# Recurrent head outputs with tokens in partitions: 32-column products in column quarters, a norm by rows, and a turn

## The diff under test

`outputs` now makes the queries' 32 columns the stationary side and moves the 128 columns of the state, so that tokens lie in partitions; each of a tile's four chunks writes its own 32 partitions. The heads share a bank for each tile. The squares are summed by ScalarE along the row, the root and reciprocal are taken on 128 x 4 values for a pair of heads, VectorE scales, and TensorE turns the pair back (`turned_outputs`) before the gate. The second pair's turn is put between the two halves of the product with `w_out`. The order in `MIXER` changes with it, and the constant matrix `ONE` goes.

```diff
-MIXER = [("keys", 0), ("cc", 0), ("keys", 1), ("ch", 0), ("rows", 0), ("cb", 0), ("osq", 0), ("keys", 2), ("sq", 0),
-         ("sq", 1), ("on", 0), ("cc", 1), ("cn", 0), ("cn", 1), ("rows", 1), ("ch", 1), ("osq", 1), ("keys", 3),
-         ("cb", 1), ("on", 1), ("rows", 2), ("osq", 2), ("sq", 2), ("sq", 3), ("rows", 3), ("cn", 2), ("cn", 3),
-         ("on", 2), ("osq", 3), ("on", 3)]
+MIXER = [("keys", 0), ("cc", 0), ("keys", 1), ("ch", 0), ("rows", 0), ("cb", 0), ("keys", 2), ("sq", 0),
+         ("sq", 1), ("rows", 1), ("cc", 1), ("osq", 0), ("cn", 0), ("cn", 1), ("ch", 1), ("keys", 3), ("od", 0),
+         ("cb", 1), ("on", 0), ("sq", 2), ("sq", 3), ("rows", 2), ("cn", 2), ("cn", 3), ("rows", 3), ("osq", 1),
+         ("od", 1)]
...
                 def outputs(h):
-                    pb, b = take(("o", g, h), (d_mix, ("on", g, h)))
-                    held.add(b)
+                    hs = slice(h * P, (h + 1) * P)
+                    for t in range(GB if h == 0 else 0):
+                        _, b = take(("o", g, t), (d_mix, ("od", g, 1, t)))
+                        held.add(b)
...
                     for t in range(GB):
-                        mm(pb[:, t * P:(t + 1) * P], V2[:, t, h * P:(h + 1) * P], ATB[:, h, t, :], True, False)
+                        pb = banks[bank_of["o", g, t]]
+                        mm(pb[:, hs], ATB[:, h, t, :], V2[:, t, hs], True, False)
                         for j in range(4):
                             n = t * 4 + j
                             prev = ST[g][:, n - 1, :] if n else STP
-                            k = mm(pb[:, n * 32:n * 32 + 32], prev[:, h * P:(h + 1) * P],
-                                   QD[:, h, n * 32:n * 32 + 32], False, j == 3)
+                            k = e.matmul(pb[j * 32:j * 32 + 32, hs], QD[:, h, n * 32:n * 32 + 32], prev[:, hs],
+                                         start=False, stop=True)
...
-                def normed(h):
-                    pb, _ = take(("on", g, h), (a_mix, ("on", g, h)))
-                    w.wait_ge(*a_mix["oq", g, h])
-                    w.wait_ge(*mix_in["con", g])
-                    mm(pb[:, 0:T], ONE, OQ[g][h], True, True).then_inc(*p_mix.mark("on", g, h))
-                    if h < 2:
-                        held.discard(bank_of["o", g, h])
+                def turned_outputs(p):
+                    pb, _ = take(("on", g, p), (d_mix, ("mix", g, 2 * p + 1)))
+                    w.wait_ge(*d_mix["od", g, p, GB - 1])
+                    for h in range(2):
+                        for t in range(GB):
+                            k = e.transpose(pb[:, (h * GB + t) * P:(h * GB + t + 1) * P], ON[g][p][:, t, h, :], IDENT)
+                    k.then_inc(*p_mix.mark("on", g, p))
...
# VectorE
-                    e.reciprocal(y, y).then_inc(*d_mix.mark("or", g, h))
...
-                    e.tensor_tensor(y, ps("o", g, h)[:, 0:T], y, ALU.mult).then_inc(*d_mix.mark("on", g, h))
...
-                    e.scalar_tensor_tensor(MIX[:, 4 + h, :], y, col("hg"), SG[:, h, :], ALU.mult, ALU.mult).then_inc(
-                        *d_mix.mark("mix", g, h))
+                def divided(p):
+                    catch_up("od", g, p)
+                    w.wait_ge(*a_mix["root", g, p])
+                    e.reciprocal(OS[g][p], OS[g][p]).then_inc(*d_mix.mark("or", g, p))
...
+                    for t in range(GB):
+                        e.tensor_tensor(ON[g][p][:, t, :, :],
+                                        ps("o", g, t)[:, 2 * p * P:2 * p * P + 2 * P].rearrange("p (h v) -> p h v", h=2),
+                                        OS[g][p][:, 2 * t:2 * t + 2].unsqueeze(2).to_broadcast([P, 2, P]),
+                                        ALU.mult).then_inc(*d_mix.mark("od", g, p, t))
+                def normed(p):
+                    catch_up("on", g, p)
+                    w.wait_ge(*p_mix["on", g, p])
+                    w.wait_ge(*a_mix["f", g, 2, 3])
+                    e.scalar_tensor_tensor(MIX[:, 4 + 2 * p:6 + 2 * p, :],
+                                           ps("on", g, p)[:, :].rearrange("p (h n) -> p h n", h=2), col("hg"),
+                                           SG[:, 2 * p:2 * p + 2, :], ALU.mult, ALU.mult).then_inc(
+                                               *d_mix.mark("mix", g, 2 * p + 1))
...
# ScalarE
-                        square(OQ[g][n], ps("o", g, n)[:, 0:T], "oq", g, n)
+                        for t in range(GB):
+                            for h in range(2):
+                                k = e.activation(ODUMP[g][:, 2 * t + h, :], ps("o", g, t)[:, (2 * n + h) * P:(2 * n + h + 1) * P],
+                                                 ACT.Square, accum_out=OS[g][n][:, 2 * t + h:2 * t + h + 1])
...
+                        e.activation(OS[g][n], OS[g][n], ACT.Sqrt, bias=EPS, scale=1.0 / P).then_inc(
+                            *a_mix.mark("root", g, n))
```

More of the change, by code:

```diff
@@ L78 @@
 for _name, _n in (("ident", 128), ("iota", 128), ("eps", 1), ("far", 1), ("dist", 1792), ("ctab", 768), ("cmask", 768),
-                  ("hmask", 128), ("smask", 512), ("blk", 128), ("all", 128)):
+                  ("hmask", 128), ("smask", 512), ("blk", 128)):
     CON[_name] = _at
@@ L111, in constants @@
     c[:, CON["blk"]:CON["blk"] + P] = (p[:, None] // 64 == p[None, :] // 64) / 64.0
-    c[:, CON["all"]:CON["all"] + P] = 1 / 128.0
     return c
@@ L443, in build @@
         MIX = buf("MIX", 8, T)
-        HM, SM, BLK, ONE = buf("HM", P), buf("SM", T), buf("BLK", P), buf("ONE", P)
+        HM, SM, BLK = buf("HM", P), buf("SM", T), buf("BLK", P)
         LB = buf("LB", 6, 4)
@@ L457, in build @@
                        for g, at in enumerate((jk_at, vt_at))] for j in range(3)]
-        OQ, ON = [[[buf(f"O{j}{g}{h}", T, at=at + (j * 4 + h) * T) for h in range(4)]
-                   for g, at in enumerate((slots_at + NC * 512, xs_at))] for j in range(2)]
+        o_at = (slots_at + NC * 512, xs_at)
+        ODUMP = [buf(f"ODUMP{g}", 2 * GB, P, at=at) for g, at in enumerate(o_at)]
+        OS = [[buf(f"OS{g}{p}", 2 * GB, at=at + 512 + 8 * p) for p in range(2)] for g, at in enumerate(o_at)]
+        ON = [[buf(f"ON{g}{p}", GB, 2, P, at=at + 1024 + 512 * p) for p in range(2)] for g, at in enumerate(o_at)]
         KEYS, QT = buf("KEYS", 16, P, at=base), buf("QT", 16, T, at=base + 8 * T)
@@ L921, in merge, with add_rows @@
                 add_rows(g, "merge", MG[g], lambda c: [d_mrg["sum", g, 2, c]])
-            def add_rows(g, name, src, ready):
+            def add_rows(g, name, src, ready, between=None):
                 units = {}
@@ L941, in add_rows @@
                     tick()
+                if between:
+                    between()
                 weights = []
@@ L1122, in mixer @@
                         outputs(n)
+                    elif what == "od":
+                        pace("od", g, n)
                     elif what == "on":
-                        normed(n)
+                        turned_outputs(n)
                     elif what == "cn":
@@ L1131, in mixer @@
                 add_rows(g, "mix", [MIX[:, c, :] for c in range(8)],
-                         lambda c: [d_mix["mix", g, c - 4] if c > 3 else d_mix["conv", g, c]])
+                         lambda c: [d_mix["mix", g, (c - 4) | 1] if c > 3 else d_mix["conv", g, c]],
+                         lambda: turned_outputs(1))
             def queries(g):
@@ L1711, in keys @@
                                                    *d_mix.mark("st", g, h, n))
[L1713 to L1716, removed]
-                    e.reciprocal(y, y).then_inc(*d_mix.mark("or", g, h))
-                    w.wait_ge(*d_mix["or", g, h])
-                    w.wait_ge(*p_mix["o", g, h])
-                    e.tensor_tensor(y, ps("o", g, h)[:, 0:T], y, ALU.mult).then_inc(*d_mix.mark("on", g, h))
-                    w.wait_ge(*d_mix["on", g, h])
+                def divided(p):
+                    catch_up("od", g, p)
+                    w.wait_ge(*a_mix["root", g, p])
+                    e.reciprocal(OS[g][p], OS[g][p]).then_inc(*d_mix.mark("or", g, p))
+                    w.wait_ge(*d_mix["or", g, p])
+                    w.wait_ge(*p_mix["o", g, 2 * p + 1])
+                    for t in range(GB):
[6 more added lines that the diff above has]
+                    w.wait_ge(*p_mix["on", g, p])
                     w.wait_ge(*a_mix["f", g, 2, 3])
-                    e.scalar_tensor_tensor(MIX[:, 4 + h, :], y, col("hg"), SG[:, h, :], ALU.mult, ALU.mult).then_inc(
-                        *d_mix.mark("mix", g, h))
+                    e.scalar_tensor_tensor(MIX[:, 4 + 2 * p:6 + 2 * p, :],
+                                           ps("on", g, p)[:, :].rearrange("p (h n) -> p h n", h=2), col("hg"),
+                                           SG[:, 2 * p:2 * p + 2, :], ALU.mult, ALU.mult).then_inc(
+                                               *d_mix.mark("mix", g, 2 * p + 1))
                 for h in range(4):
@@ L1740, in mixer @@
```

(23 more changed lines are left out.)

## The program it belongs to

```python
def hgrn2_mixer(q, f_pre, v, g, lb, gain):
    ...
    A = jnp.einsum('bhnck,bhnsk->bhncs', q_dec, k_dec)
    A = jnp.where(causal, A, 0.0)
    o_intra = jnp.einsum('bhncs,bhnsv->bhncv', A, vh)
    ...
    def step(state, xs):
        dec_n, k_n, v_n, q_n = xs
        o_n = jnp.einsum('bhck,bhkv->bhcv', q_n, state)
        state = dec_n[..., None] * state + jnp.einsum('bhck,bhcv->bhkv', k_n, v_n)
        return state, o_n
    ...
    o = o_intra + jnp.moveaxis(o_inter, 0, 2)
    o = o * lax.rsqrt(jnp.mean(o * o, axis=-1, keepdims=True) + EPS) * gain.astype(f32)
    o = o * jax.nn.silu(heads(g.astype(f32)))
```

## Baseline

| what | value |
|---|---|
| time, median of 3 runs | 2393.83 us (2393.09 to 2395.37) |
| span of the profiled execution | 2397.1 us |
| TensorE matmuls, busy | 2168.8 us, 90% |
| weight loads, busy | 1496.8 us, 62% |
| VectorE, busy | 1508.5 us, 63% |
| ScalarE, busy | 573.6 us, 24% |
| chain that ended last | PE 48%, DVE 24%, DMA 19%, POOL 4%, issue 3% |
| mean rate of the DMA engines | 286 GB/s |

### Its profile

The page is one execution under the profiler, slowest core; times in us unless marked ns, Lnnn a source line. Parts: engine busy times, 40 slices in busy tenths (PEclk is TensorE's granted clock), DMA queues, the critical chain, the costliest instruction groups (busy, mean ns, idle before and its releaser), DMA issues.

```text
span 2397.1 us, 24792 instructions
## 1 busy us (share of the span) xinstructions
PE 2168.8 (90%) x8876; PEld 1496.8 (62%) x8876; DVE 1508.5 (63%) x3442; ACT 573.6 (24%) x1562; POOL 890.7 (37%) x772
## 2 busy tenths in 40 slices
PE   8999999999999989888999999898544999999993
PEld 7788778747868766666688647667333644444441
DVE  1033221203437769999788767878999977666666
ACT  2242121103112112422122213111976700000000
POOL 0000000000004447866344455435665366555553
PEclk9999999999999988899999999899876999999997
DMA  6633344444358998998899999878998699999997
GB/s 195 185 97 115 120 149 152 158 140 147 122 161 314 324 331 316 377 389 307 308 341 358 339 395 362 305 261 319 330 355 313 221 382 407 409 409 409 409 409 282
DMA packets 296971, 684.46 MB, mean 286 GB/s; under 512 B 21264, under 2 KB 134160, under 8 KB 296592
## 3 DMA queue, kind: packets, MB, share of 16 engines
q0 software_dynamic: 110592, 402.70, 44.5%
q1 hardware_dynamic: 180192, 267.59, 32.7%
q10 hardware_dynamic: 6064, 12.59, 1.5%
HBM read 680.71 MB, written 2.10 MB: 285 GB/s over the span
## 4 chain that ended last, share of the span: by engine, by line
PE 48%; DVE 24%; DMA 19%; POOL 4%; issue 3%; ACT 1%; ACTq 0%; DVEq 0%; POOLq 0%
PE bank L660 36%; PE wide L660 11%; DVE SLOT L1928 10%; DMA SLOT<-in_peer_v,EI 8%; DMA SLOT<-in_peer_u,EI 7%; POOL SLOT L2524 4%; DVE ACC L1944 3%; DMA W<-in_w_in 2%; DVE X L1944 1%; DMA W<-in_w_down 1%; DVE OH L1827 1%; DVE EX L1832 1%; PE bank L692 1%; DVE SCORED L1770 0%; DVE I L1776 0%
## 5 line engine op out<-in xcount | busy, mean ns | idle before, releaser
L2524 POOL DMA_INDIRECT SLOT<-in_peer_u,EI x512 | 601.4, 1175 | 1234.3 <-DVE EI L1841 750.5
L660 PE MATMUL bank<-HT,W 128*128 128x256 f32 x3104 | 711.5, 389 | 11.3 <-DVE HT L1284 3.3
L660 PEld LDWEIGHTS bank<-HT,W 128*128 128x128 f32 x3104 | 599.0, 195 | 101.9 <-issue 11.6
L2524 POOL DMA_INDIRECT SLOT<-in_peer_v,EI x256 | 289.1, 1129 | 249.3 <-DVE ACC L1944 104.8
L1928 DVE CUSTOM_DVE_ANT_0 SLOT<-SLOT,H 128x1024 f32<-128x1024 f32 x256 | 303.6, 1220 | 42.8 <-DMA SLOT<-in_peer_u,EI 42.4
L660 PE MATMUL bank<-H,SPREAD 128*128 128x512 f32 x680 | 306.0, 599 | 7.3 <-DMA H<-in_peer_v 6.7
L660 PEld LDWEIGHTS bank<-H,SPREAD 128*128 128x128 f32 x680 | 124.4, 190 | 182.6 <-issue 128.6
L660 PE MATMUL wide<-HT,W 128*128 128x256 f32 (+1 forms) x928 | 213.9, 385 | 4.0 <-DVE Y L1470 3.4
L1944 DVE SCALAR_TENSOR_TENSOR X<-SLOT,AA,X 128x1024 f32<-128x1024 f32 x128 | 164.4, 1285 | 82.8 <-DMA SLOT<-in_peer_v,EI 80.7
L660 PEld LDWEIGHTS wide<-HT,W 128*128 128x128 f32 (+1 forms) x928 | 176.0, 191 | 31.8 <-issue 5.8
L1928 DVE CUSTOM_DVE_ANT_0 SLOT<-SLOT,ACC 128x1024 f32<-128x1024 f32 x128 | 155.0, 1223 | 61.8 <-DMA SLOT<-in_peer_u,EI 61.6
(11 more groups left out here) (435 smaller groups left out, 2559.3 us busy)
## 6 DMA issues: line engine op xcount, KB each, us to landing
W<-in_w_in SPq DMA_DIRECT2D x68, 1024.0 KB, 7.8
W<-in_w_up SPq DMA_DIRECT2D x44, 1024.0 KB, 5.3
H<-in_peer_v SPq DMA_DIRECT2D x85, 512.0 KB, 6.8
JK<-in_peer_v SPq DMA_DIRECT2D x43, 512.0 KB, 6.7
W<-in_w_down SPq DMA_DIRECT2D x20, 1024.0 KB, 6.0
W<-in_peer_wq SPq DMA_DIRECT2D x16, 1024.0 KB, 5.9
W<-in_w_o SPq DMA_DIRECT2D x8, 1024.0 KB, 5.1
W<-in_w_out SPq DMA_DIRECT2D x8, 1024.0 KB, 6.2
```

Source lines behind the costliest of these rows:

```text
L660: return e.matmul(out, lhsT, rhs, start=start, stop=stop)
L2524: e.indirect_dma_start(out=SLOT_OF[s], out_offset=None, in_=a["peer_v_2"] if i >= P else a["peer_u_2"], in_offset=bass.IndirectOffsetOnAxi ...
```

## Timing with the edit

About level: a run takes 0.25% less time than it did.

| | median us | runs |
|---|---|---|
| before | 2393.83 | 7 runs, 2392.34 to 2396.18 |
| after | 2387.14 | 7 runs, 2386.02 to 2391.96 |

The ratio is 0.9975 with a 95% interval of 0.9965 to 0.9984: the kernel is 6.7 us faster. The two profiled executions lie 7.0 us apart (spans of 2397.1 and 2390.1 us); both lie at the upper end of their kernel's times, and their distance is near that of the medians.

A forecast was written before the change was run, and what follows sets the result against it. The prediction took TensorE to bound the first group's mixer, with VectorE and DMA limiting the second's gain; some 7 us whole plus 4 of some 8 gave 10 to 11 us: 2383.5 us, 8 times in 10 between 2376 and 2391.

The forecast's parts named there:

- Column quarters overlap like row quarters, 0.35 us for four products: Mixer's state products: those in column quarters of the array overlap as row quarters do, so four need about 0.35 us.
- That spares 0.6 us sixteen times, 9.6 us: State products of every tile and head: 0.6 us spared sixteen times, 9.6 us, half of it in each group.
- The end of the mixer gives 2.5 us in the first group and 3 to 4 in the second: Mixer's end: heads' norm off TensorE's path, convolution's norm earlier; about 2.5 us in the first group, 3 to 4 second.
- The turns cost about what the products with ones did: TensorE in the mixer: turning the outputs back costs about as much as the former products with ones.
- The first group's 7 us pass whole: First group's mixer, TensorE nearly always busy: its gain of some 7 us should reach the kernel's time whole.
- The second group keeps only half: Second group's mixer: of some 8 us half counts, 4 us; VectorE is busy 56.8 of 64 us, DMA at 0.80.
- The strongest way to a slower kernel: Mixer: quarters one by one with drains, 0.4 us sixteen times, 2 us of waits, against 3 won: 2400 us; slower 0.05.

## Looking back

### Why the prediction was right in direction and range, and high in size

The forecast was 2383.5 us (2376 to 2391), the time 2387.14: 10.3 us were promised and 6.7 came.

The main cause of the gain is a pair of things that TensorE feels in the mixer. First, the quarter products overlap: four state products of a tile take 0.35 us in place of 0.9, and a head's outputs 1.55 to 1.66 us in place of 2.24 to 2.34. With full-width products put back in their place, the stretch from a group's first outputs to the next norm lost 2.06 of the 2.6 us that it had won in the first group and 1.37 of 3.6 in the second (there in part at a lower granted clock), and the kernel took 2392.78 us, which can't be told from the time before the change. Second, the last heads' norm no longer stands ahead of the product with the output weights, and the fourth head's outputs are done while VectorE is at the convolution's norm. With the last turn put back ahead of that product alone, TensorE waited 4.42 and 5.96 us, and the kernel took 2395.69 us, more than before the change. The whole gain needs both, and the new order of the mixer's end without either gave nothing (2393.47 us).

In the first group's timeline the 2.6 us add up. The first three heads' outputs give 2.3 us, a product with ones that went 0.3, and the end of the mixer 1.8. The fourth head's key products take 1.8 of this back, nearly all of it by a new wait.

The steps of the forecast, one by one:

- *Column quarters overlap like row quarters, 0.35 us for four products.* Right in the mechanism, and the 0.35 us were measured to the digit. The digit is partly luck: the eight loads are through in 0.16 us, and the rest is the 0.20 us in which the loads stand still at the return to full size, which the estimate didn't have.
- *That spares 0.6 us sixteen times, 9.6 us.* This is the term that was mis-sized. A head lost 0.58 to 0.79 us and not 1.2, which makes 5.7 us for eight heads. Most of the rest goes to the change of the array's shape: a full-size product takes 0.42 us ahead of quarter products where it took 0.22. And the forecast took the 0.97 us in which the old loads ran, while the next work stood only 0.90 us behind the first of them. With a head's full-size products put together and its quarter products put together, a head took 1.33 us in place of 1.65. The Trainium skill states in "TensorEngine Tiling (Array Packing)", section Tiling Modes, that a change of the tiling mode drains the engine while a change of the tile does not; the trace agrees, with the 0.20 us in which the loads stand still at the return to full size. In the forecast the drain stood only in its way to a slower kernel.
- *The end of the mixer gives 2.5 us in the first group and 3 to 4 in the second, beside the heads.* The part from the third head's outputs on fell by 2.6 and 2.8 us, but 0.8 us of each are the third head's own. The 1.8 us that are left in the first group come from the fourth head. Its outputs took 2.24 us ahead of the convolution's last norm products, and now they are hidden behind them: from these to the last convolution row it is 5.8 us before (663.38 to 669.14) and 5.75 after (663.80 to 669.55). The turn inside the next product takes 0.4 us back. So what the fourth head's products were spared was counted twice, once with the heads and once here.
- *The turns cost about what the products with ones did.* Right: 0.55 and 0.75 us for the two pairs in the first group, against two products of 0.3 to 0.4 us for each.
- *The first group's 7 us pass whole.* There were 2.6 us (a stretch of 69.56 us after 72.16). Whether they passed whole isn't shown, as the two profiles already differ by 3.45 us ahead of this stretch. Of the size that is missing, a new wait took 1.7 us: ScalarE's squares and a table load of 1.28 us had come between the convolution's norm product and its root. VectorE then freed a bank late for the fourth head's key products. With the squares moved one step earlier the wait went in this group, and the kernel took 2382.05 us. The Trainium skill gives 1283 ns for a table load in "ScalarE: Activation LUTs", section What ACT_TABLE_LOAD costs, and a drain on top of that, about 2.66 us for a switch. The load agrees, but the switch doesn't: ScalarE's read of the sum began at 645.23 and took 0.23 us, and the root began at 646.77, so the measured 1.3 us decide.
- *The second group keeps only half, since gathered expert jobs fill VectorE.* The size was near (3.6 us, from 79.83 to 76.25), and that is in good part luck. The half was taken of 8 us that were never there: the heads and the end were mis-sized in this group as in the first. Nor were the 56.8 us of VectorE in those 64 all expert jobs; the 23 jobs took 27.3 us and reciprocals of 128 x 256 values 12.2. 62 jobs ran beside the mixer in place of 63, and the stretch from the next norm to the end was 795.3 us after 794.6, so that little was lost to jobs put off. What the waits for VectorE cost TensorE here was not tried apart. The longest, 3.48 us in the fourth head's key products, was there before the change too (3.42 us), but this part grew by 1.0 us.
- *The strongest way to a slower kernel, drains at each change of shape and waits for VectorE's scaling.* Both exist: the array changes its shape four times a head, and TensorE waited 0.42 us for VectorE's scaling ahead of the first pair's turn in the second group. But this case was built on quarters that run one by one, and they overlap.

How much of the end's gain in the second group is owed to VectorE's shorter reciprocals was not tried apart. With full-width products, the new order and the short reciprocals, that group's stretch was still 2.2 us shorter than before the change, though the whole time showed no gain.

### What to carry to other kernels

Products with few columns are worth turning so that they sit in column quarters, but put those of one shape together: here each return to full size stopped the weight loads for 0.20 us. When a step is moved on one engine, look at what it then stands ahead of on the others: here four squares and a table load, cheap by themselves, cost TensorE 1.7 us two engines further on. And a norm's last step is best put inside the next product, behind the operands that are ready anyway: ahead of it, TensorE waited over 4 us here.

### What the runs showed of the hardware that was not expected

A short wait of TensorE can cost more than itself. With a head's products grouped by shape, TensorE waited 1.18 us for a bank at 652 us, as long as it does after the change alone, and the next two convolution features took 8.46 us in place of 6.77. Windows of that kernel (stretch, length, busy us of five engines, granted clock, DMA share, GB/s):

```profile
640.00:653.00 13.00, 11.90 (x69) 10.28 (x67) 7.12 (x15) 4.09 (x14) 0.00 (x0) 1.00 0.39 119
653.00:656.00 3.00, 3.00 (x9) 2.33 (x8) 2.62 (x9) 0.00 (x0) 0.00 (x0) 0.56 0.49 187
656.00:659.00 3.00, 3.00 (x14) 2.60 (x13) 2.58 (x8) 0.01 (x1) 0.00 (x0) 0.87 0.00 0
659.00:662.00 3.00, 3.00 (x16) 2.62 (x15) 0.01 (x1) 0.40 (x1) 0.00 (x0) 1.00 0.00 0
```

The granted clock is at 0.56 in the 3 us behind the wait, close to the lower of its two levels (1.2 GHz, half of 2.4), and back at 1.00 by 659 us. In the profile of the changed kernel the same features behind the same wait took 6.77 us. The kernel with the turn put back ahead of the output product is the same program up to this point, and there they took 8.46 us behind 1.18 us of waiting. So one program can differ by 1.7 us from one execution to the next for one such wait; what decides it isn't shown. In the second group TensorE waits 3.4 to 3.5 us at this place, before the change as after it, and its features took 8.30 to 9.59 us in every profile with that wait. With the squares earlier it was 1.83 us, with 1.45 more between the two features, and the clock stayed at 1.00. This is part of why differences of 2 us are read from stretches here, and not from the whole time.
